# An encoder on one core: GpSimd's first table and the second powers moved behind the gate product, and expert results written to memory and added in the eighth turn

## What was changed

Front: GpSimd's first table waits for the scores, the row maxima and the gate result, uses its ordinary scratch, and the wait for it on ScalarE goes; its load of the q table for k=1 is issued inside the first table's work. VectorE makes the second powers p2 after the gate result and not before the row maxima. The transposes of token tile 0 stand inside the last quarter of the output product, VectorE makes that tile's low part before it adds tile 1's rest, and TensorE starts tile 0's first gate and up products with no transposes ahead.

Experts: in each of turns 1 to 8 ScalarE scales the result of the expert before (in turn 1 there is none, and the factor is zero) into y_row, and GpSimd writes its rows with an indirect DMA to their places in memory (y_d, zeroed ahead). In the eighth turn four pieces of 512 KB are read back and VectorE adds them to res. The eighth turn stands outside the loop. Scatters by matmul are left for overflow turns and for the one after the last turn; with no overflow, that one still runs.

```diff
+            sp.dma_start(w1q[1].rearrange("z a b c -> z (a b c)"), a["s5_bt"][0]).then_inc(s["b0_in"], 16)
             sp.wait_ge(s["q_out"], 16 * 4)
-            sp.wait_ge(s["p2_ok"], 1)
-            sp.dma_start(w1q[1].rearrange("z a b c -> z (a b c)"), q_of(0)).then_inc(s["q0_in"], 16)
-            sp.dma_start(w1q[0].rearrange("z a b c -> z (a b c)"), a["s5_bt"][0]).then_inc(s["bt0_in"], 16)
+            sp.dma_start(w1q[0].rearrange("z a b c -> z (a b c)"), q_of(0)).then_inc(s["b0_in"], 16)
...
-            pool.wait_ge(s["q0_in"], 16)
-            pool.wait_ge(s["bt0_in"], 16)
-            w1_pool(w1q[1], w1q[0], early_t)
+            pool.wait_ge(s["b0_in"], 32)
+            ln_params(0)
+
+            pool.wait_ge(s["sc_sb"], HQ)
+            pool.wait_ge(s["mx_ok"], 2)
+            pool.wait_ge(s["sv_ps"], 1)
+            pool.wait_ge(s["bo_ok"], 1)
+            load_bt(1, Bt)
+            w1_pool(w1q[0], w1q[1], w1_t, lambda: load_q(1, w1q[1]))
             pool.sem_inc(s["w1_early"], 1)
-            store_w1(0, w1q[1])
-            ln_params(0)
-
-            pool.wait_ge(s["w1_out"], 16)
-            pool.wait_ge(s["pv_ps"], 1)
-            pool.wait_ge(s["bT_ps"], 1)
-            load_q(1, w1q[1])
-            load_bt(1, Bt)
+            store_w1(0, w1q[0])
             for k in range(1, KT):
                 if k + 1 < KT:
-                    if k > 1:
-                        pool.wait_ge(s["w1_out"], 16 * k)
+                    pool.wait_ge(s["w1_out"], 16 * k)
                     load_q(k + 1, w1q[(k + 1) % 2])
...
             pool.wait_ge(s["rt_ps"], MT)
-            pool.memset(scat[:].bitcast(F32), 0.0).then_inc(s["scat_sb"], 1)
+            pool.memset(row_i[:].bitcast(F32), 0.0)
             pool.memset(w_slot[:], 0.0).then_inc(s["w_ok"], 1)
+            pstep(pool.memset(got, 0.0))
+            for piece in y_pieces:
+                pool.dma_start(piece, got).then_inc(s["rows_out"], 16)
 
...
+            def put_back(i):
+                pool.dma_start(y_rowf if i % 2 else y_back, y_pieces[i]).then_inc(s["back_in"], 16)
+
+            pool.wait_ge(s["rows_out"], 16 + 16 * 2 * MT)
             for turn in range(1, 1 + NE):
+                pool.wait_ge(s["y_row_ok"], turn)
+                pool.indirect_dma_start(y_d, bass.IndirectOffsetOnAxis(row_i[:], 0), y_rowf, None
+                                        ).then_inc(s["y_out"], 16)
+                if turn == NE:
+                    pool.wait_ge(s["y_out"], 16 * NE)
+                    put_back(0)
+                    put_back(1)
                 fetch(turn)
+            for i in range(2):
+                pool.wait_ge(s["back_ok"], i + 1)
+                put_back(2 + i)
             n_over = pool.value_load(over_i[0:1, 0:1], min_val=0, max_val=NOV)
             for i in range(NOV):
                 with pool.If(n_over > i):
@@ -698,7 +719,6 @@
...
+                        if (m, n, k) == (1, 1, KT // 2):
+                            turn_x(None, 0, None, (0,))
...
-            turn_x(None, 0, first_gate_up)
+            first_gate_up(0)
+            turn_x(None, 0, first_gate_up, (1,))
...
-            def expert_pe(turn):
+            def expert_pe(turn, late_put=False, late_end=False):
 
                 def turn_weights():
+                    if late_end:
+                        for m in range(MT):
+                            pe.transpose(ps[:, 2, m * P:(m + 1) * P], pgc[:, m, :], ident[:])
                     for m in range(MT):
-                        pe.transpose(ps[:, 2, m * P:(m + 1) * P], pgc[:, m, :], ident[:])
-                    for m in range(MT):
-                        mm = pe.matmul(ps[:, 2, MT * P:MT * P + 1], pgc[:, m, :], combx[:, m, bass.ds(turn, 1)],
+                        mm = pe.matmul(ps[:, 2, MT * P:MT * P + 2], pgc[:, m, :], slotx[:, m, :, bass.ds(turn, 1)],
                                        start=m == 0, stop=m == MT - 1)
                     mm.then_inc(s["scat_ps"], 1)
...
+                def put_rows():
+                    if late_put:
+                        scatter(turn)
+                    else:
+                        pe.wait_ge(s["y_row_ok"], turn)
+
+                swiglu_pe(pe, turn, put_rows, number_rows, turn_rows, turn_weights,
                           lambda: pe.wait_ge(s["xe_lo"], 2 * turn + 2))
 
...
-            with pe.Fori(1, 1 + NE) as turn:
+            with pe.Fori(1, NE) as turn:
                 expert_pe(turn)
+            expert_pe(NE, False, True)
...
-            act.wait_ge(s["w1_early"], 1)
...
+            def put_row(turn):
+                act.wait_ge(s["w_ok"], turn)
+                act.wait_ge(s["down_ok"], turn * NCH)
+                act.activation(y_row[:], ps[:, 0:2, :], ACT.Copy, scale=w_slot[:]).then_inc(s["y_row_ok"], 1)
+
             def put_high(turn):
                 act.wait_ge(s["w_ok"], turn)
                 act.wait_ge(s["down_ok"], turn * NCH)
+                act.wait_ge(s["back_ok"], 4)
                 act.activation(y_hi[:], ps[:, 0:2, :], ACT.Copy, scale=w_slot[:]).then_inc(s["y_hi_ok"], 1)
 
-            def expert_act(turn):
-                swiglu_act(act, turn, lambda i: uses(turn, i), lambda: put_high(turn), lambda: xe_high(turn + 1))
+            def expert_act(turn, late_put=False, late_end=False):
+                swiglu_act(act, turn, lambda i: uses(turn, i),
+                           (lambda: put_high(turn)) if late_put else (lambda: put_row(turn)),
+                           lambda: xe_high(turn + 1))
                 act.wait_ge(s["scat_ps"], turn)
-                act.copy(scat[:].rearrange("z m n -> z (m n)"), ps[:, 2, 0:MT * P]).then_inc(s["scat_sb"], 1)
+                if late_end:
+                    act.copy(scat[:].rearrange("z m n -> z (m n)"), ps[:, 2, 0:MT * P]).then_inc(s["scat_sb"], 1)
+                else:
+                    act.wait_ge(s["y_out"], 16 * turn)
+                    act.copy(row_i[:], ps[:, 2, MT * P + 1:MT * P + 2])
                 act.copy(w_slot[:], ps[:, 2, MT * P:MT * P + 1]).then_inc(s["w_ok"], 1)
 
             act.preload_act_table(ACT.Silu)
...
-            crb, cib = (v.unsqueeze(2).to_broadcast([P, NT, L + 1]) for v in (cr, ci))
-            pcv = [v.rearrange("z (k d p) l -> z k d p l", k=KT, d=2) for v in (pc_a, pc_b)]
-            for x, (c0, c1, op) in enumerate(((crb, cib, SUB_), (cib, crb, ADD))):
-                tt(pc_a, pa[:, 0], c0, MUL)
-                tt(pc_b, pa[:, 1], c1, MUL)
-                for d in range(2):
-                    order = slice(0, L + 1) if d == 0 else slice(L, None, -1)
-                    tt(p2[:, x, :, d], pcv[0][:, :, d, :, order], pcv[1][:, :, d, :, order], op)
-            dve.sem_inc(s["p2_ok"], 1)
-
...
             dve.sem_inc(s["bo_ok"], 1)
 
+            crb, cib = (v.unsqueeze(2).to_broadcast([P, NT, L + 1]) for v in (cr, ci))
+            pcv = [v.rearrange("z (k d p) l -> z k d p l", k=KT, d=2) for v in (pc_a, pc_b)]
+            for x, (c0, c1, op) in enumerate(((crb, cib, SUB_), (cib, crb, ADD))):
+                tt(pc_a, pa[:, 0], c0, MUL)
+                tt(pc_b, pa[:, 1], c1, MUL)
+                for d in range(2):
+                    order = slice(0, L + 1) if d == 0 else slice(L, None, -1)
+                    tt(p2[:, x, :, d], pcv[0][:, :, d, :, order], pcv[1][:, :, d, :, order], op)
+
...
-            norm(0, rest_of("op_ps"), lambda m: x1_low(0) if m else None)
+            norm(0, lambda m: rest_of("op_ps")(m) if not m else (x1_low(0), rest_of("op_ps")(m)))
...
+            ts(rowx[:, :, 1:1 + NE], m2, float(SEQ), 1.0, MUL, ADD)
+            tt(rowx[:, :, 1:1 + NE], rowx[:, :, 1:1 + NE], tok_i[:].unsqueeze(2).to_broadcast([P, MT, NE]), ADD)
...
+            def add_back(i):
+                dve.wait_ge(s["back_in"], 32 * (i // 2 + 1))
+                if i == 0:
+                    dve.wait_ge(s["acc_ok"], 4)
+                step(dve.tensor_tensor(res[:, i % MT], res[:, i % MT], y_rowf if i % 2 else y_back, ADD))
+                dve.sem_inc(s["back_ok"], 1)
+
+            def expert_dve(turn, late_put=False, add_rows=False):
                 def after_chunk(c):
-                    if 1 <= c <= 4:
+                    if add_rows and c in (5, 9):
+                        add_back(0 if c == 5 else 2)
+                        add_back(1 if c == 5 else 3)
+                    if late_put and 1 <= c <= 4:
                         add_outputs(turn, (c - 1) // 2, (c - 1) % 2)
```

More of the change, by code:

```diff
@@ L136, in build @@
         comb = sbuf("comb", [MT, NE])
-        posx, selx, combx = (sbuf(n, [MT, TURNS + 1]) for n in ("posx", "selx", "combx"))
+        posx, selx = (sbuf(n, [MT, TURNS + 1]) for n in ("posx", "selx"))
+        slotx = sbuf("slotx", [MT, 2, TURNS + 1])
+        combx, rowx = slotx[:, :, 0, :], slotx[:, :, 1, :]
         over = sbuf("over", [6, NE])
@@ L153, in build @@
         got_i = sbuf("got_i", [1], U32)
+        row_i = sbuf("row_i", [1], U32)
```

(89 more changed lines are left out.)

6 lines of the change are left out of this document (2 added, 4 removed).

## The program it belongs to

```python
def mixer_ab(x, w_in, sink, w_s, b_s, sgu_g, sgu_b, w_out, cos, sin):
    h = x @ w_in
    q, k, v, z_u, z_v = jnp.split(h, ...)
    a_out = window_attention(apply_rope(q), apply_rope(k), v, sink)
    b_out = spatial_gating(z_u, z_v, w_s, b_s, sgu_g, sgu_b)   # gelu(u) * (w_s @ norm(gelu(v)) + b_s)
    return jnp.concatenate([a_out, b_out], axis=-1) @ w_out

def swiglu(x, w_gate, w_up, w_down):        # 1024 -> 2816 -> 1024
    return (jax.nn.silu(x @ w_gate) * (x @ w_up)) @ w_down

def moe_swiglu(x, router_w, w_gate, w_up, w_down):
    top_val, top_idx = lax.top_k(t @ router_w, 2)
    top_w = jax.nn.softmax(top_val, axis=-1)
    combine = einsum('tk,tke->te', top_w, one_hot(top_idx, 8))
    for e in range(8):
        out = out + combine[:, e:e + 1] * swiglu(t, w_gate[e], w_up[e], w_down[e])

# layer 0: x = layer_norm(ALPHA * x + mixer_ab(x)); x = layer_norm(ALPHA * x + swiglu(x))
# layer 1: x = layer_norm(ALPHA * x + mixer_c(x));  x = layer_norm(ALPHA * x + moe_swiglu(x))
```

## Where the time went without the edit

| what | number |
|---|---|
| time, median of 3 | 1361.12 us |
| time of the profiled execution | 1356.44 us |
| its span | 1354.6 us |
| PE busy | 1223.2 us (90%) |
| VectorE (DVE) busy | 1123.2 us (83%) |
| ScalarE (ACT) busy | 754.1 us (56%) |
| GpSimd (POOL) busy | 137.1 us (10%) |
| moved by DMA | 411.90 MB, mean 304 GB/s |

### Profiler output for the unedited kernel

The page is one execution under the profiler, slowest core; times in us unless marked ns, Lnnn a source line. Parts: engine busy times, 40 slices in busy tenths (PEclk is TensorE's granted clock), DMA queues, the critical chain, the costliest instruction groups (busy, mean ns, idle before and its releaser), DMA issues.

```text
span 1354.6 us, 18527 instructions
## 1 busy us (share of the span) xinstructions
PE 1223.2 (90%) x6682; PEld 976.8 (72%) x6682; DVE 1123.2 (83%) x1161; ACT 754.1 (56%) x752; POOL 137.1 (10%) x157
## 2 busy tenths in 40 slices
PE   7957799999567695999999999999999999999994
PEld 4533577778457584788888888888888888888883
DVE  7865899997638756698998998998999998998986
ACT  1350333342123344577777777777777677777772
POOL 0144600000050002700000000000000000000000
PEclk9989899999756696899999999999999999999997
DMA  8376698989688654399899899999898998998950
GB/s 301 77 279 158 250 336 283 289 338 305 224 333 339 285 188 184 117 372 378 345 374 377 332 372 363 362 366 368 350 377 343 368 380 347 364 382 330 371 221 32
DMA packets 74934, 411.90 MB, mean 304 GB/s; under 512 B 8968, under 2 KB 22024, under 8 KB 29320
## 3 DMA queue, kind: packets, MB, share of 16 engines
q1 hardware_dynamic: 68248, 378.78, 72.2%
q0 software_dynamic: 6640, 32.51, 7.9%
HBM read 386.62 MB, written 24.64 MB: 304 GB/s over the span
## 4 chain that ended last, share of the span: by engine, by line
PE 71%; DVE 18%; DMA 5%; issue 3%; ACT 2%; SPq 1%; DVEq 0%; ACTq 0%
PE ps L616 20%; PE ps L618 19%; PE ps L617 19%; DVE mem L1367 8%; DVE ffn_wl L1623 3%; PE ps L769 3%; PE ps L875 2%; DMA mem<-in_ffn_w 2%; PE ps L635 2%; SPq L405 1%; DVE res L1374 1%; DVE sg L1367 1%; DMA mem<-in_s_bt 1%; PE ps L975 1%; DMA t_d<-mem 1%
## 5 line engine op out<-in xcount | busy, mean ns | idle before, releaser
L706 DVE TENSOR_TENSOR wl<-mem,wh 128x2048 fp32r<-128x2048 f32 x266 | 609.3, 2293 | 77.7 <-ACT wh L675 75.8
L675 ACT CAST wh<-mem 128x2048 fp32r<-128x2048 f32 x266 | 508.8, 1913 | 134.9 <-PE ps L618 134.7
L616 PE MATMUL ps<-wh,xl 128*128 128x512 f32 x712 | 286.1, 402 | 1.4 <-DVE xl L1629 1.4
L618 PE MATMUL ps<-wh,xh 128*128 128x512 f32 x712 | 278.6, 391 | 0.0
L617 PE MATMUL ps<-wl,xh 128*128 128x512 f32 x712 | 278.1, 391 | 0.0
L618 PEld LDWEIGHTS ps<-wh,xh 128*128 128x128 f32 x712 | 134.0, 188 | 29.0
L616 PEld LDWEIGHTS ps<-wh,xl 128*128 128x128 f32 x712 | 134.1, 188 | 27.0 <-DVE xl L1629 1.6
L617 PEld LDWEIGHTS ps<-wl,xh 128*128 128x128 f32 x712 | 134.4, 189 | 25.5
L616 PE MATMUL ps<-wh,hTl 128*128 128x512 f32 x352 | 137.7, 391 | 0.0
L618 PE MATMUL ps<-wh,hTh 128*128 128x512 f32 x352 | 137.3, 390 | 0.0
L617 PE MATMUL ps<-wl,hTh 128*128 128x512 f32 x352 | 137.0, 389 | 0.0
(11 more groups left out here) (252 smaller groups left out, 1541.4 us busy)
## 6 DMA issues: line engine op xcount, KB each, us to landing
mem<-in_moe_w SPq DMA_DIRECT2D x266, 1024.0 KB, 6.8
mem<-in_ffn_w SPq DMA_DIRECT2D x33, 1024.0 KB, 8.7
w_d<-mem SPq DMA_DIRECT2D x8, 1152.0 KB, 7.2
mem<-w_d SPq DMA_DIRECT2D x8, 1152.0 KB, 8.0
w_d<-mem POOLq DMA_DIRECT2D x8, 1024.0 KB, 8.4
mem<-w_d SPq DMA_DIRECT2D x8, 1024.0 KB, 8.7
mem<-in_glu_w SPq DMA_DIRECT2D x8, 1024.0 KB, 12.7
mem<-q_d POOLq DMA_DIRECT2D x7, 1024.0 KB, 15.4
```

The costliest lines, as they stand in the source:

```text
L616: pe.matmul(o, ll, rh, start=start, stop=False)
L618: return pe.matmul(o, lh, rh, start=False, stop=stop)
L675: act.copy(wh[:, j, :], ring[:, slot, :]).then_inc(s["gu_hi" if j < 2 else "dn_hi"], 1)
L706: dve.tensor_tensor(wl[:, j, :], ring[:, slot, :], wh[:, j, :].bitcast(F32), ALU.subtract).then_inc(s["gu_lo" if j < 2 else "dn_lo"], 1)
```

## Measured

Faster: a run takes 1.1% less time than it did.

The changed kernel took 1343.66 us (median of 4 runs, 1336.96 to 1346.73) against 1360.92 us before: a ratio of 0.9885, 95% interval [0.9853, 0.9917]. By this ratio it is faster by 1.15%, 15.7 us, where 30 us had been forecast; the two medians alone give 17.3 us (a quotient of 0.9873, inside the interval).

A forecast was written before the change was run, and what follows sets the result against it. TensorE was taken to bound the experts, VectorE's chain the stretch from scores to gate result. From 1361 us, 14.5 (experts) and 15.5 (front) were subtracted to give 1331 us, range 1322 to 1344.

The forecast's parts named there:

- 14.5 from the experts: Expert part: net gain of about 14.5 us from matmul scatters and transposes left out, less about 1 us of added cost.
- 15.5 from the front: Front: net gain of about 15.5 us, from 7.5 and 11 us gained and about 3 us given back.
- Each turn becomes about 1.9 us shorter, 13.9 us for the scatters and 1.5 for the transposes: Experts, TensorE: eight scatters of eight matmuls each save 13.9 us, fourteen transposes of one-hot matrices about 1.5 us.
- 0.5 MB more a turn is carried by the ring of weight buffers: Expert turns: the new traffic needs 377 GB/s where 362 was moved; the ring of eleven slots was expected to carry it.
- VectorE's lost additions shortened nothing: Expert turns: VectorE loses four adds of 0.68 us a turn, claimed to shorten nothing.
- The small operations and the turn outside the loop cost about 1 us: Experts: two extra VectorE operations ahead of the first gather and the turn outside the loop may cost about 1 us.
- VectorE's chain before the gate result gets 7.5 us shorter: Front, scores to gate result: six VectorE stretches beside GpSimd's first table cost about 9 us, of which 7.5 were counted.
- Tiles 0 and 1 untied bring 11 us, and about 3 us are given back to GpSimd's tables: Feed-forward start: untying both tiles' low parts gains 11 us; tables one and two overlapping normalization and first chunk cost about 3.
- Moving the powers saves nothing: Front: the powers were before a wait for scores, so moving them was claimed to save nothing.

## Review

### Why the prediction was wrong

30 us were forecast, 14.5 from the experts and 15.5 from the front; 15.7 came by the ratio, 17.3 by the medians. In what follows "h" is VectorE's product of silu and up part, one for each chunk of a feed-forward part or an expert, and TensorE waits for it.

**The main cause of the measured outcome** is that eight scatters by matmul went from the expert part, which TensorE bounds, while the front, forecast at 15.5 us, gave nothing measurable when it was changed alone. With the expert part alone changed the kernel took 1351.41 us beside 1359.88 (ratio 0.9926, interval [0.9898, 0.9954]): 0.74 of the 1.15%. With the front alone changed it took 1360.01 (ratio 1.0009, interval [0.9979, 1.0038]). In the profiles, 10.7 of the 12.6 us gained lie between the experts' first h and the end.

**"Each turn becomes about 1.9 us shorter, 13.9 us for the scatters and 1.5 for the transposes": right for the scatters, but the transposes brought next to nothing.** Turns 2 to 7 became 1.76 us shorter (96.88 to 95.12); nearly all of it is in the second chunk of a turn, 9.85 us before and 8.15 after, where the scatter stood. The first turn gained more, its first two chunks taking 19.96 us before and 16.45 after. The tenth chunk, in which the one-hot transposes stood, took 9.30 us before and 9.28 after.

**"0.5 MB more a turn is carried by the ring of weight buffers": right.** 376 GB/s were moved in a turn, and TensorE had 0.09 us free in 95.30. That VectorE's lost additions shortened nothing, as said, fits this, but was not tested alone.

**"The small operations and the turn outside the loop cost about 1 us": the term was mis-sized, because the additions of the eighth turn were left out of it.** The turn outside the loop costs nothing that shows: with the additions left out, the first ten chunks of the eighth turn took 86.02 us, those of the seventh 86.07. Nor do the two small operations ahead of the first gather: from the start of the S5 part to the experts' first h it was 172.5 us before and 172.1 after. But four additions of 1.2 us, two in one chunk ahead of the h that TensorE needs next, lengthened the eighth turn; with them left out, and everything else kept, the experts took 5.9 us less from first to last h. So 14.5 us were forecast and 10.7 came in the profiles.

**"VectorE's chain before the gate result gets 7.5 us shorter": right, and more.** The operations of this chain ran without the stretches, and the output product began 12.2 us earlier (85.8 against 98.0 us), 2.8 us of which were there already when the row maxima of the scores were done (62.5 against 65.3 us). With GpSimd's first table alone put back beside the scores it began 9.2 us later.

**"Tiles 0 and 1 untied bring 11 us, and about 3 us are given back to GpSimd's tables": this is the step that failed.** The moved table did not leave VectorE's path; it moved from one part of it to the next. The powers, which the change put in the same place, took 18.3 us beside it; with the table back beside the scores they took 5.0. Tile 0's normalization took 15.2 us (105.06 to 120.30), before 7.0, because the second table ran beside it. TensorE waited 8.63 us for it inside the product, since the transposes now stand there. From the start of the output product to the feed-forward part's first h it was 59.8 us before and 68.7 after: 8.9 us were lost where 8 net were to be won. With the arithmetic of GpSimd's first three tables left out it was 49.7 us, so in the changed kernel they cost 19.0 us there, against the 3 us forecast. Two of the three stood in this stretch before as well, and what they cost there was not measured; the 3 us of the forecast counted these two alone and left out the moved one.

**"Moving the powers saves nothing": about true of where they came from, but where they went was not asked.** With the powers (VectorE's second powers p2) alone put back ahead of the row maxima the product began 1.3 us later, less than the 2.1 us by which kernels with the same front differ there, and the first h came 11.6 us earlier; the kernel took 1338.30 us (ratio 0.9830, interval [0.9789, 0.9870], beside 0.9885, [0.9853, 0.9917] for the changed kernel; the two intervals overlap, and it is the earlier h that shows the cause).

**Not in the prediction: the feed-forward part takes back a part of any lead.** The first h was 15.9 us earlier with the tables' arithmetic left out and 11.6 us earlier with the powers put back; at the start of the S5 part 6.4 and 3.9 us of that were left. In the first case the chain of waits stood 22.7 us for a load of weights early in the feed-forward part, 15.8 in the changed kernel, and the third h came 26.4 us after the second (19.95), so part of the lead turned into a wait for weights. In the second case such a load stood in the chain for 15.2 us, no longer than in the changed kernel, so it explains no loss; there 4.9 us went ahead of the second h, because GpSimd's third table stood beside VectorE's work on the first chunk (a low part of the weights took 4.25 us, usually 2.29). What took the rest was not separated. At the other end the feed-forward part waits for operands of the last tables, which GpSimd's queue loads; the chain of waits of the changed kernel:

```profile
317.16 13.39 DMA mem<-in_s_bt
...
336.04 16.04 DMA mem<-in_s_bt
```

The kernel before has such waits there too, 15.82 us for a load of weights and 13.04 for one of these operands, so they are no effect of the change.

**What stays open:** the expert part alone gives 1351.4 us, both parts together 1343.7, and the front alone nothing. The interval of the front alone allows it 0.2%, or 3 us; the ratios of the changed kernel and of the expert part alone differ by 0.4%, and their intervals overlap. The profiles of the new front differ among themselves by more than the question: with the same front code the output product began at 85.8 to 87.9 us and S5 at 381.3 to 387.9 us; with the old front S5 began at 382.8 and 387.5. Whether the front adds something on top was not settled.

### What to carry to other kernels

Work moved off one stretch of a chain has to be priced where it lands: look at what VectorE does beside GpSimd in the new place, how many of its operations read two SBUF tensors, and whether another engine's transposes wait for them. Four deferred additions, two to a chunk and ahead of the operation that the bounding engine waited for, cost 5.9 us; spreading them, or putting them behind that operation, is the obvious remedy, which no run tried. A lead won ahead of a long stage can be worth less than its length at that stage's end; here 11.6 us were worth 3.9, and 15.9 were worth 6.4.

### What the runs showed of the hardware

Which operations of VectorE stretch beside GpSimd depends on the operation and its operands, not on its size. The timelines of the kernel before, VectorE and GpSimd:

```profile
66.44 2.19 DVE L1367 TENSOR_TENSOR mem<-mem 128x8 f32<-128x8 f32 x1
68.79 0.69 DVE L1535 TENSOR_REDUCE mem<-mem 128x8 f32<-128x512 f32 x1 [0.15 <-DVE mem L1367]
69.51 1.56 DVE L1371 TENSOR_SCALAR mem<-mem 128x8 f32<-128x8 f32 x1
...
66.26 2.36 POOL L499 TENSOR_TENSOR mem<-mem 128x1024 f32<-128x1024 f32 x1
68.69 2.35 POOL L500 TENSOR_TENSOR mem<-mem 128x1024 f32<-128x1024 f32 x1
```

A product of two 128x8 tensors took 2.19 us, ending at 68.63 us, where GpSimd's operation ended (68.62); a reduction over 512 elements beside the next one took 0.69 us, its usual time, and a 128x8 multiplication by a constant, usually 0.17 us, took 1.56 and ended at 71.07, where that GpSimd operation ended (71.04). The Trainium skill, page "SBUF — State Buffer", section "Who interferes with whom", says of this that a VectorE operation with two SBUF inputs contends with a GpSimd operation that reads SBUF, that the one that starts second is blocked for the whole of the other, that a tensor_scalar can take the shared ports too, and that a reduction never contends on this chip. The rows agree with all of it: the GpSimd operations that began at 66.26 and 68.69 us held up the product and the multiplication that started behind them (66.44, 69.51), and not the reduction. In the changed kernel a product of 128x1 in the normalization took 2.00 us beside the second table (at 114.83; 0.16 us in the kernel before, at 119.24), so an operation of one element per partition lost 1.84 us, nearly as much as one of 1024: the last operation of the same normalization took 3.44 us (at 116.86), before 1.29.

A single core moved 376 GB/s through a whole expert turn with TensorE at full clock and busy for 95.21 of 95.30 us.
